# Output projection of a differential-attention layer: part of it moved into the last value groups, prompt units ordered by tile

**Trace summary.** How to read it: one execution, slowest core, us unless ns; L and a number is a source line. 1 busy time by engine, 2 the same in 40 slices (tenths; PEclk the granted TensorE clock), 3 DMA queues, 4 the chain that set the end, 5 groups by cost and what they waited for, 6 DMA issues and landing times. The chain is left out here.

```text
span 1432.9 us, 31639 instructions
## 1 busy us (share of the span) xinstructions
PE 1274.6 (89%) x12696; PEld 743.6 (52%) x12696; DVE 700.4 (49%) x1883; ACT 421.7 (29%) x1136; POOL 173.1 (12%) x251
## 2 busy tenths in 40 slices
PE   8999999996998998939999999677787799999887
PEld 4445555544557555535555455455554355755453
DVE  5345757685654121257244353588755565321123
ACT  3034556553111211143112202244446211121112
POOL 2012332331010000021022000110000001000002
PEclk9999999998997999969999999998879899799998
DMA  6152453347318999963467899899989613899925
GB/s 240 59 154 61 128 174 84 84 146 238 149 46 320 374 364 355 356 249 105 149 242 298 298 362 388 319 407 408 386 328 351 252 60 122 319 378 359 349 73 188
DMA packets 133909, 348.27 MB, mean 243 GB/s; under 512 B 22603, under 2 KB 52478, under 8 KB 125566
## 3 DMA queue, kind: packets, MB, share of 16 engines
q1 hardware_dynamic: 115378, 311.53, 60.4%
q10 hardware_dynamic: 13388, 16.82, 3.5%
q0 software_dynamic: 4992, 17.83, 3.3%
HBM read 302.61 MB, written 43.52 MB: 242 GB/s over the span
## 5 line engine op out<-in xcount | busy, mean ns | idle before, releaser
L449 PE MATMUL bank<-wring,xT 128*128 128x512 f32 x448 | 200.9, 602 | 1.9 <-DVE xT L430 1.1
L449 PEld LDWEIGHTS bank<-wring,xT 128*128 128x128 f32 x448 | 84.1, 192 | 101.4 <-issue 100.1
L1523 PE MATMUL bank<-wring,xT 128*128 128x512 f32 x256 | 118.9, 618 | 2.0 <-DVE xT L1443 2.0
L949 PE MATMUL bank<-xT,wring 128*128 128x512 f32 x256 | 113.6, 601 | 4.0 <-DVE hgrn_g L766 4.0
L2892 DVE STREAM_TRANSPOSE attn_k_pages<-attn_k_pages 128x1024 f32<-128x1024 f32 x64 | 77.6, 1232 | 43.5 <-DMA attn_k_pages<-cache_k 43.1
L949 PEld LDWEIGHTS bank<-xT,wring 128*128 128x128 f32 x256 | 48.7, 193 | 65.3 <-issue 59.6
L1523 PEld LDWEIGHTS bank<-wring,xT 128*128 128x128 f32 x256 | 49.2, 198 | 59.2 <-issue 59.1
L2892 DVE STREAM_TRANSPOSE wring<-wring 128x1024 f32<-128x1024 f32 x44 | 52.8, 1224 | 45.2 <-DMA wring<-cache_k 45.2
L2401 PE MATMUL bank<-xT,wring 128*128 128x512 f32 x128 | 58.1, 607 | 0.0
L1745 DVE TENSOR_TENSOR attn_qo<-attn_qo,bank 128x128 f32<-128x128 f32 x32 | 7.8, 283 | 83.5 <-ACT attn_qo L1696 83.5
L1745 DVE TENSOR_TENSOR hgrn_g<-hgrn_g,bank 128x128 f32<-128x128 f32 x32 | 7.7, 284 | 79.3 <-ACT hgrn_g L1696 79.3
(11 more groups left out here) (478 smaller groups left out, 2377.0 us busy)
## 6 DMA issues: line engine op xcount, KB each, us to landing
attn_k_pages<-cache_k SPq DMA_DIRECT2D x64, 512.0 KB, 7.6
wring<-cache_v SPq DMA_DIRECT2D x56, 512.0 KB, 7.8
wring<-cache_k SPq DMA_DIRECT2D x44, 512.0 KB, 7.0
moe_wd<-moe_w_down SPq DMA_DIRECT2D x20, 1024.0 KB, 12.9
attn_shared<-cache_v SPq DMA_DIRECT2D x40, 512.0 KB, 5.7
wring<-moe_w_gate SPq DMA_DIRECT2D x18, 1024.0 KB, 11.7
wring<-moe_w_up SPq DMA_DIRECT2D x18, 1024.0 KB, 13.6
wring<-a_w_in SPq DMA_DIRECT2D x16, 1024.0 KB, 9.2
```

The costliest lines, as they stand in the source:

```text
L449: last = nc.tensor.matmul(bank[:, :], xT[:, c, cols(t)], w[:, c, :], start=(c == 0), stop=(c == DC - 1))
L949: last = nc.tensor.matmul(bank[:, :], lhsT, k.xT[:, c, 0:SEQ], start=(c == 0), stop=(c == DC - 1))
L1523: last = nc.tensor.matmul(bank[:, :], k.xT[:, c, cols(t)], w[:, c, :], start=(c == 0), stop=(c == DC - 1))
```

**Timings so far.**

- time, median of 2 runs: 1433.45 us (1431.74 to 1435.17)
- profiled execution: time, span: 1434.65 us, 1432.9 us
- TensorE busy: 1274.6 us (89%)
- VectorE busy: 700.4 us (49%)
- ScalarE busy: 421.7 us (29%)
- bytes moved, mean rate: 348.27 MB, 243 GB/s

**Reference program.**

```python
hn = rmsnorm(h, norm_mix_w[l])
q = (hn @ b_w_q[j]).reshape(B, T, B_HEADS, 2, B_DH)          # 8 heads, two maps of 64
if sample: o = diff_attn_sample(q, kk, v_sh, cache_k, cache_v, page_table, lam)
else:      o = diff_attn_prompt(q, kk, v_sh, lam)            # a = softmax1 - lam * softmax2; o = a @ v
o = rmsnorm(o, b_subln_w[j], SUBLN_EPS) * (1.0 - lam_init)   # over the 128 values of each head
mix = o.astype(x.dtype).reshape(B, T, B_WIDTH) @ b_w_o[j]    # 1024 x 1024
h = h + mix
h = h + hier_moe(rmsnorm(h, norm_ffn_w[l]), moe_w_group[l], moe_w_sub[l], moe_w_gate[l], moe_w_up[l], moe_w_down[l])
```

**Patch.** The prompt units are ordered by tile (0 and 2 of each head, then 1, then 3) and begin at slot 14. The remaining projections are packed two to a slot in slots 0 to 9 and one in slots 10 to 13. One value buffer of the rotation gives its place to an early load of half 0 of the output weights; values rotate over two buffers from group 7 on. Tiles 0, 2, 1 and 3 are scaled on ScalarE and turned on TensorE in slots 23, 24, 27 and 35, with the head gain applied when they are copied out, and half 0 of tiles 0, 2 and 1 is projected in slots 34, 35 and 36. The other half of the weights is loaded within the last value loads, and half 0 a second time behind them. Placed sample outputs are added up in SBUF, not in a PSUM bank. A new tail projects what is left, in the order of TAIL_PARTS.

```diff
-PROJECT_AT = {0: (4, 5), 1: (6, 7), 2: (8, 9), 3: (10, 11), 4: (12,), 5: (13,), 6: (14, 15), 7: (16,), 8: (17, 18), 9: (19,),
-              **{s: (s + 10,) for s in range(10, 18)}}
-K_IN_VALUES = 9
-V_EARLY = 11
-VALUE_SLOT = [2] * (V_EARLY - 2) + [0, 2] + [(0, 1, 5)[(s - V_EARLY) % 3] for s in range(V_EARLY, STEPS - 4)] + [3, 4, 5, 1]
-UNITS = [unit for h in range(0, HEADS, 2) for unit in
-         (((h, 3),), ((h, 0), (h, 2)), ((h, 1), (h + 1, 1)), ((h + 1, 3),), ((h + 1, 0), (h + 1, 2)))]
-FIRST = 18
+PROJECT_AT = {**{s: (2 * s + 4, 2 * s + 5) for s in range(10)}, **{s: (s + 14,) for s in range(10, 14)}}
+K_IN_VALUES = 7
+V_EARLY = 7
+VALUE_SLOT = [2] * (V_EARLY - 2) + [0, 2] + [(s - V_EARLY) % 2 for s in range(V_EARLY, STEPS - 4)] + [3, 4, 1, 3]
+UNITS = [((h, 0), (h, 2)) for h in range(HEADS)] + [((h, 1), (h + 1, 1)) for h in range(0, HEADS, 2)] + [((h, 3),) for h in range(HEADS)]
+FIRST = 14
...
+LATE = (0, 2, 1, 3)
+LATE_SCALE = {FIRST + HEADS + 1: 0, FIRST + HEADS + 2: 1, FIRST + HEADS + HEADS // 2 + 1: 2, FIRST + 2 * HEADS + HEADS // 2 + 1: 3}
+LATE_TURN = dict(LATE_SCALE)
+LATE_PROJECT = {34: (0, 0), 35: (1, 0), 36: (2, 0)}
...
+                    if s in LATE_TURN:
+                        late_turn(s, LATE_TURN[s], 0)
+                    if s in LATE_PROJECT:
+                        late_project(s, *LATE_PROJECT[s])
+                    if s in LATE_TURN:
+                        late_turn(s, LATE_TURN[s], 1)
...
                     if v_s == V_EARLY + 1:
+                        late_weights(0)
+                        sp.wait_ge(valued, V_EARLY + 1)
                         values_in(V_EARLY + 2)
                     v_s = s - LAG
                     if v_s >= V_EARLY + 3:
-                        sp.wait_ge(valued, v_s - 2)
+                        sp.wait_ge(valued, v_s - 1)
                         values_in(v_s)
...
-                for v_s in (STEPS - 2, STEPS - 1):
-                    sp.wait_ge(valued, v_s - 3)
-                    values_in(v_s)
+                sp.wait_ge(valued, STEPS - 5)
+                values_in(STEPS - 2)
+                sp.wait_ge(valued, STEPS - 4)
+                k.load_weights(sp, column_halves(a["b_w_o"][0], HB))
+                sp.wait_ge(valued, STEPS - 3)
+                values_in(STEPS - 1)
                 new_values(sp, DEC_B - 1)
+                sp.wait_ge(valued, STEPS - 2)
                 k.load_weights(sp, column_halves(a["b_w_o"][0], 0))
-                sp.wait_ge(valued, STEPS - 2)
-                k.load_weights(sp, column_halves(a["b_w_o"][0], HB))
...
+TAIL_ORDER = (0, 2, 1, PT, 3)
+TAIL_PARTS = ((0, 1), (2, 1), (1, 1), (PT, 1), (PT, 0), (3, 1), (3, 0))
...
+        project(0)
+        project(1)
+        turn()
+        norm_turn(0)
+        project(2)
+        logits(0)
+        norm_turn(1)
+        place(0)
+        project(3)
+        w[0] = k.take_weights(pe)
+        project(4)
+        logits(1)
+        norm_turn(2)
+        place(1)
+        gather(0)
+        project(5)
+        logits(2)
+        norm_turn(3)
+        place(2)
+        gather(1)
+        project(6)
+        logits(3)
+        place(3)
+        gather(2)
+        norm_turn(4)
+        logits(4)
+        gather(3)
+        place(4)
+        gather(4).then_inc(routing.gathered, 1)
```

More of the change, by code:

```diff
@@ L1359, in gpsimd @@
         self.k.order_n["gpsimd"] = ch.n
-        for i, t in enumerate(ORDER):
+        for i, t in enumerate(self.order):
             pool.wait_ge(routing.slots_ready, i + 1)
@@ L1594, in tensor, with __init__, stat, scalar @@
         gather(NT - 1).then_inc(routing.gathered, 1)
+        pe.wait_ge(routing.summed, NT)
+        nc.tensor.matmul(k.ps[7][:, NT * E:(NT + 1) * E], routing.onesq[:, :], routing.both_sum[:, :], start=True, stop=True)\
+            .then_inc(routing.counted, 1)
+TAIL_ORDER = (0, 2, 1, PT, 3)
+TAIL_PARTS = ((0, 1), (2, 1), (1, 1), (PT, 1), (PT, 0), (3, 1), (3, 0))
+class MixOutTail(MixOut):
+    def __init__(self, k, tag, ctx, o, part_of, xs, gate, eps, moe, slots_x, routing):
+        super().__init__(k, tag, ctx, o, part_of, xs, gate, eps, moe, slots_x, routing)
+        self.order, self.parts = TAIL_ORDER, len(TAIL_PARTS)
+        self.sq = self.by_head(xs[:, PT, :])
+    def stat(self, n):
+        return self.k.head_squares[:, PT, :] if n == 0 else self.stats[:, n - 1, PT, :]
+    def scalar(self, act):
+        k, nc, half = self.k, self.nc, DC // 2
+        def sample_squares():
+            nc.scalar.activation(self.sq, self.by_head(self.o), ACT.Square).then_inc(self.squared, 1)
+        def seed():
+            act.wait_ge(self.averaged, 1)
+            nc.scalar.activation(self.stat(2), self.stat(1), ACT.Sqrt).then_inc(self.seeded, 1)
+        def turned_out():
+            act.wait_ge(self.turned, 1)
+            src = k.ps[1][:, :].rearrange("p (c n) -> p c n", c=half)[:, :, 0:rows(PT)]
+            nc.scalar.activation(k.xT[:, half:DC, cols(PT)], src, ACT.Copy).then_inc(self.out_a, 1)
+        def squares(i):
+            t = self.order[i]
+            act.wait_ge(self.added, max(n for n, part in enumerate(TAIL_PARTS) if part[0] == t) + 1)
+            for n in range(2):
+                part = slice(n * HB, (n + 1) * HB)
+                nc.scalar.activation(self.xs[:, t, part], k.h[:, t, part], ACT.Square, scale=1.0 / 32.0,
+                                     accum_out=self.mean[:, n, t:t + 1]).then_inc(self.n_squared, 1)
+        def root(i):
+            t = self.order[i]
+            act.wait_ge(self.n_mean, i + 1)
+            nc.scalar.activation(self.mean[:, 3, t:t + 1], self.mean[:, 2, t:t + 1], ACT.Sqrt).then_inc(self.n_root, 1)
+        def norm_out(i):
+            t = self.order[i]
+            act.wait_ge(self.n_turned, i + 1)
+            src = k.ps[3][:, :].rearrange("p (c n) -> p c n", c=half)[:, :, 0:rows(t)]
+            nc.scalar.activation(k.xT[:, half:DC, cols(t)], src, ACT.Copy).then_inc(self.n_out_a, 1)
+        sample_squares()
+        seed()
+        squares(0)
+        root(0)
+        turned_out()
+        squares(1)
+        norm_out(0)
+        root(1)
+        squares(2)
+        norm_out(1)
+        root(2)
+        squares(3)
+        norm_out(2)
+        root(3)
+        norm_out(3)
+        squares(4)
+        root(4)
+        norm_out(4)
+    def vector(self, dve):
+        k, nc, half, routing = self.k, self.nc, DC // 2, self.routing
+        ch = Chain(dve, k.order["vector"], k.order_n["vector"])
+        logit_bank, pos_bank = k.ps[6], k.ps[7]
+        def sample_means():
+            dve.wait_ge(self.squared, 1)
+            nc.vector.tensor_reduce(out=k.head_squares[:, PT, :], in_=self.sq, op=ALU.add, axis=AX.X).then_inc(self.summed, 1)
+            dve.wait_ge(self.summed, 1)
+            nc.vector.tensor_scalar(self.stat(1), self.stat(0), 1.0 / P, self.eps, ALU.mult, ALU.add).then_inc(self.averaged, 1)
+            dve.wait_ge(self.averaged, 1)
+            dve.wait_ge(self.seeded, 1)
+            inverse_root(dve, ch, nc, *(self.stat(n) for n in range(1, 5)))
+        def sample_scale():
+            for h in range(HEADS):
+                part = self.part_of(PT, h)
+                last = nc.vector.scalar_tensor_tensor(out=part, in0=part, scalar=self.stats[:, 3, PT, h:h + 1],
+                                                      in1=self.gate(PT)[:, h, :], op0=ALU.mult, op1=ALU.mult)
+            last.then_inc(self.gated, 1)
+        def turned_out():
+            dve.wait_ge(self.turned, 1)
+            src = k.ps[0][:, :].rearrange("p (c n) -> p c n", c=half)[:, :, 0:rows(PT)]
+            nc.vector.tensor_copy(k.xT[:, 0:half, cols(PT)], src).then_inc(self.out_v, 1)
+        def add(m):
+            t, n = TAIL_PARTS[m]
+            dve.wait_ge(self.projected, m + 1)
+            for src, part in token_parts(k.ps[4 + m % 2], k.h, n, t):
+                last = nc.vector.tensor_tensor(part, part, src, ALU.add)
+            last.then_inc(self.added, 1)
+        def norm(i):
+            t = self.order[i]
+            m = [self.mean[:, n, t:t + 1] for n in range(6)]
+            by_feature = lambda ap: ap.rearrange("p (q c) -> p q c", c=DC)
+            dve.wait_ge(self.n_squared, 2 * i + 2)
+            nc.vector.tensor_scalar(m[2], m[1], m[0], EPS, ALU.add, ALU.add).then_inc(self.n_mean, 1)
+            dve.wait_ge(self.n_mean, i + 1)
+            dve.wait_ge(self.n_root, i + 1)
+            inverse_root(dve, ch, nc, m[2], m[3], m[4], m[5])
+            if i == 0:
+                dve.wait_ge(self.moe.norm_in, 16)
+            nc.vector.scalar_tensor_tensor(out=self.xs[:, t, :].rearrange("p (c q) -> p q c", c=DC),
+                                           in0=by_feature(k.h[:, t, :]), scalar=m[5],
+                                           in1=by_feature(self.moe.norm[:, :]), op0=ALU.mult, op1=ALU.mult).then_inc(self.n_xs, 1)
+        def norm_out(i):
+            t = self.order[i]
+            dve.wait_ge(self.n_turned, i + 1)
```

(159 more changed lines are left out.)

153 lines of the change are left out of this document (117 added, 36 removed).

**Effect.** Run time went up by 3.0%.

The changed kernel took 1476.62 us (median of 2 runs, 1472.71 and 1480.52) against 1433.45 us: a ratio of 1.030, with a 95% interval of 1.017 to 1.043. That it is slower is clear of the noise; whether by more than 2% is not. In every later comparison the kernels with the new walk and tail were slower as well, by 1.9 to 3.4%. Ratios leave out executions in a slower state of the chip (one of the reordered tail's four, one of the kernel before). The profiled execution spans 1471.0 us against 1432.9 us, so 38.1 us have to be found.

The account below looks back on a forecast made before the run. TensorE was taken to fill the early walk, transfers to limit it from step 10, and the last projection to set the finish. Tail gain 32 less walk loss 15 gave 17 us: 1416 us, between 1394 and 1439.

Parts of the forecast that it names:

- both halves of the sum: Tail and walk: 32 us gained in the tail, less 15 us by which the walk ends later, 17 us gained.
- 15 were counted: End of the walk: put 15 us later, after the delay at step 10, the weight load and some time returned.
- I count 32 us: Tail: 37 us gained from projections, turns and the first idle stretch, less perhaps 5 us given back.
- the first idle stretch with its scaling and turn: Start of the tail: about 11 us gained, since the first projection needs only what is already turned.
- the 5 us put against them: Tail: the vector chain of norms and routing, now nearer to TensorE, gives back perhaps 5 us.
- Step 10 begins some 20 us later: Walk, steps 4 to 9: four projections moved in, 29 us, less about 8 us of waits there.
- the 8 us of waits that were to absorb a part: Walk, steps 4 to 9: about 8 us of existing waits offset part of the 29 us of moved projections.
- 10 us of the 20: Late walk: the stall around 900 to 920 and the slow last units may return some 10 us.
- the way to the other side: Walk: one value buffer fewer, 1.5 us in each of some 18 transfer-bound steps, 27 us more, about 1443 us.
- 2 MB, 5 us: Walk from step 10, limited by transfers: 2 MB of weights added, 5 us at 408 GB/s.

**Why the prediction was wrong.**

The forecast was 1416 us, a gain of 17; measured were 1476.6 us, a loss of 43. The main cause is that both halves of the sum failed. The tail gave nothing back for the work taken out of it: it got 9.4 us longer where 32 us were to be gained. And the walk, which the transfers limit, was lengthened by 30.9 us where 15 were counted: by a value buffer given up (12.8 us), by weight loads set among and ahead of the values (13.7) and by the three late projections (9.1), not by the matmuls moved to earlier steps.

- **"I count 32 us" for the tail: wrong, and the larger error.** The sum was three projections (22 us), the turns of four tiles (4) and the first idle stretch with its scaling and turn (11), less 5 for VectorE's chain of norms and routing. The work did leave, some 27 us of projections and turns by their durations before, and the first projection started 3.4 us behind the walk instead of 11.1, so 7.7 of the 11 us came. (The first turn stood in both terms.) What failed is the 5 us put against them. In the new program order the two engines take turns: logits of a tile, its routing choice (3.6 us), the norm of the next tile (3.4 us), its turn, the next projection. Up to the first expert matmul TensorE was idle for 38.1 us where it had been for 16.0, 29.2 us of it for norms, and the instructions that had stayed took some 14 us longer: -27 + 22 + 14 is the 9 us lost. With the same instructions in another order (norm ahead of the choice, ready projections ahead of the matmuls that wait for it) the waits for norms fell to 5.1 us and this stretch from 123.7 to 104.2 us; the kernel took 1459.5 us. So 19.5 us of the missing gain are shown to be order; even so the gain against the old tail is 10 us, not 32.
- **The granted clock fell with the idle time**, which the prediction left out: up to the last projection it was 0.93 in the old tail, 0.77 in the new one, 0.82 with the reordered one. This is where the 14 us show: at a full clock one projection took 7.0 to 7.1 us in the walk's last steps, in the new tail 7.8 to 8.8 us, and a group of 16 matmuls that took 2.00 us at a granted clock of 1.00 took 3.71 us at 0.50. The Trainium skill, page "TensorE: Matmul & The Clock Gate", section "HAM oscillation — how this bites in real kernels", describes waits between short bursts of matmuls that send the array back to half clock, so that a wait costs more than its length. This trace agrees, at 0.77 against 0.93; the waits there are for transfers, here they were for VectorE.
- **"Step 10 begins some 20 us later": right in kind, and irrelevant.** It came 27 us later, counted from step 0, because the packed steps fill TensorE (97.66 of 101.46 us); of the 8 us of waits that were to absorb a part, 4.1 were there and 3.8 stayed. I let 10 us of the 20 come back by the walk's end. With this schedule alone in the kernel before, all of it came back: each later stretch of the walk was shorter, it ended 4.4 us earlier, and the kernel took 1433.5 us, ratio 1.001. With the packed projections but the prompt units and the value rotation begun as late as before, it took 1448.0 us. The time was lost at step 10 and not at the end.
- **The value buffer, named as the way to the other side: right, and mis-sized.** I had it at 27 us; added to that schedule alone, two buffers for three moved the walk's end by 12.8 us and the kernel to 1450.3 us. The loss lies in steps 10 to 20 (5.4 us) and in the last steps (7.3 us), where the transfers' share fell from 0.95 to 0.91 and from 0.97 to 0.94; in steps 10 to 20 the queue's waits for value matmuls rose from 9.5 to 20.6 us. Steps 20 to 31 took 117.3 us in both kernels.
- **The weights: "2 MB, 5 us", mis-sized.** The extra early load, and the other half set ahead of the last value group, moved the walk's end by 13.7 us: without the late work, taking both away brought it from 473.2 to 459.5 us after step 0. Of the 13.7 us 6.4 were there by step 31, when only the early load had run. Two such loads of 2 MB at 408 GB/s would be about 10 us, an estimate. The prediction counted the early load alone; no run took away one without the other.
- **The late work on TensorE had no term of its own in the walk.** Without the three projections (21.3 us of matmuls, 3 x 7.1) the walk ended 9.1 us earlier, so more than half was hidden; the late scaling and turning cost nothing that shows. The order of units by tile shows nothing either (1.0 us).

In sum, counted from step 0, the end of the walk moved by -4.4 (schedule), +12.8 (two buffers), +1.0 (unit order), +13.7 (weight loads), -1.3 (late turns), +9.1 (late projections): 30.9 us, each from one profiled execution. The reordered tail gains just 10 us because its TensorE is still busy for 82.2 us, 16.0 less than in the old tail and not 27, at a clock of 0.82 up to the last projection and 0.58 behind it (0.93 and 0.65 in the old one), and idle for 22.0 us instead of 16.0. Open is whether an order exists that keeps the clock up there; no run went further.

**What to carry to other kernels.**

Work taken out of a latency-bound tail is worth what it does on the chain between the engines, not its length: it may be the filler of waits, so write down the new order of both engines and walk one tile through it before counting a gain, and price what stays at the clock that a more idle TensorE was granted. In a stage that transfers limit, a buffer of the rotation and loads set among the others can cost more than the TensorE time that moves in: here 12.8 and 13.7 us, against 9.1 us for 21.3 us of matmuls. A step that starts late in the middle of such a stage proves nothing; compare the ends of the stage.

**What was not expected of the hardware.**

The start of step 0 differed between kernels with the same instructions ahead of it: 661.1 us in the run with packed projections alone, 675.1 us in the one without late projections. The stretch from the start to step 0, first of the kernel without late projections, then of the changed kernel:

```profile
0.00:675.11 675.11, 607.18 (x5668) 345.51 (x5668) 339.88 (x876) 224.49 (x505) 114.21 (x161) 0.94 0.57 192
```

```profile
0.00:666.18 666.18, 598.80 (x5668) 343.87 (x5668) 340.16 (x876) 224.23 (x505) 114.39 (x161) 0.95 0.57 194
```

The same 5668 matmuls kept TensorE busy for 8.4 us longer, at a clock of 0.94 against 0.95; its idle time differs by 0.5 us. One of the places where this arises, the same 22 matmuls in both, with no idle time:

```profile
109.46:120.58 11.12, 11.12 (x22) 4.68 (x21) 2.28 (x6) 4.50 (x6) 5.17 (x4) 0.77 0.01 1
```

```profile
108.46:117.05 8.59, 8.59 (x22) 3.80 (x21) 2.76 (x8) 4.50 (x6) 5.17 (x4) 1.00 0.01 2
```

In both kernels TensorE had waited 2.87 us just before. So almost all of the shift of 8.9 us is TensorE at a lower granted clock. What sets it was not tried, and with one profiled execution of each kernel it is not shown whether it belongs to the kernel or to the execution. A gain of 9.1 us in a later stage vanished in the total for this reason, and only the trace, cut at the same events, showed it.
